# Hybrid decoder layer: inputs laid out transposed in memory, the transposed x requested by ScalarE's queue and the weights by SyncE's

### What is the reference?

```python
h = rmsnorm(x, attn_norm_g[l], NORM_EPS)
proj = h @ w_in[l]
u, q_swa, k_swa, v_swa, q_mem, gate_logits = jnp.split(proj, offs, axis=-1)
y_ssm = s5_branch(u, log_dt, a_re, a_im, b_re, b_im, c_re, c_im, ...)   # state-space, chunked
y_swa = swa_branch(q_swa, k_swa, v_swa, positions, ...)                 # rope, window 128
mem_h = rmsnorm(mem, mem_norm_g[l], NORM_EPS)
mk, mv = jnp.split(mem_h @ w_mem_kv[l], 2, axis=-1)
y_mem = mem_branch(q_mem, mk, mv, ...)
merged = (gates[:, :, 0] * (y_ssm @ w_br_ssm[l]) + gates[:, :, 1] * (y_swa @ w_br_swa[l])
          + gates[:, :, 2] * (y_mem @ w_br_mem[l]))
x = x + merged @ w_out[l]
x = x + moe_ffn(rmsnorm(x, ffn_norm_g[l], NORM_EPS), ...)               # 32 experts, 403 MB of weights
```

### Which lines change?

The host hands over x and mem a second time with channels first (`x_t`, `mem_t`), the small parameters as columns (`columns`), and the state-space b and c with states first (`b_c`). The kernel loads these straight into `hT`, `memT`, `gT_all`, `prmT` and the b/c tiles, and multiplies by the gain in place. The transposes of x, mem, the parameters and c are gone. ScalarE's queue requests the gains, `x_t` in three parts, and the parameters; SyncE's queue requests u, q0, then x itself, positions, q1, b/c, mem, kv, `mem_t`. The block qm moves ahead of mk and mv; ScalarE squares mem before it empties q1.

```diff
-    ["gparam"] + [f"xT{t}{h}" for t in range(TT) for h in range(2)]
-    + ["param", "u0", "u1", "q00", "q01", "cparam", "q10", "q11"]
...
+    [f"{name}{t}" for name in ("u", "q0", "q1", "kv", "qm", "mk", "mv") for t in range(TT)]
...
-BLOCKS = (["u", "q0", "q1", "kv", "mk", "mv", "qm"] + ...
+BLOCKS = (["u", "q0", "q1", "kv", "qm", "mk", "mv"] + ...
+XT_PARTS = (0, 1, 4, KD)
+PARTS = {"u": (0, 1, 2, 4)}
...
         @block.sync
-            for t in range(TT):
-                for h in range(2):
-                    sp.dma_start(xres[:, t, 512 * h:512 * h + 512],
-                                 x[P * t:P * t + P, 512 * h:512 * h + 512]).then_inc(x_in[t][h], 16)
             load_block(0)
             load_block(1)
             for t in range(TT):
+                sp.dma_start(xres[:, t, :], x[P * t:P * t + P, :]).then_inc(x_in[t], 16)
+            for t in range(TT):
                 sp.dma_start(posi[:, t:t + 1], positions[P * t:P * t + P].unsqueeze(1)).then_inc(posi_in, 16)
...
             load_block(2)
+            sp.dma_start(at(74, 2, 256), b_c[:, 0:2, :]).then_inc(bc_in, 16)
+            sp.dma_start(at(78, 2, 256), b_c[:, 2:4, :]).then_inc(cr_in, 16)
             sp.dma_start(mem_tm, mem.rearrange("(t p) n -> p t n", p=P)).then_inc(mem_in, 16)
...
             load_block(3)
+            sp.dma_start(memT, mem_t).then_inc(memT_in, 16)
+            load_block(4)
+            load_block(5)
...
         @block.scalar
+            act.dma_start(gT_all[:, :], columns[:, 0:24]).then_inc(gains_in, 16)
+            for i in range(3):
+                ks = slice(XT_PARTS[i], XT_PARTS[i + 1])
+                act.dma_start(hT[:, ks, :], x_t[:, ks, :]).then_inc(xT_in[i], 16)
+            act.dma_start(prmT[:, :], columns[:, 24:98]).then_inc(prm_in, 16)
...
+            for k in range(4, KD):
+                nc.scalar.mul(hT[:, k, :], hT[:, k, :], gT_all[:, k:k + 1]).then_inc(hT_high, 1)
+            act.wait_ge(prm_in, 16)
+
+            act.wait_ge(angle_ready, 1)
+            nc.scalar.activation(tb[:, 10:12, :], tb[:, 8:10, :], ACT.Sin).then_inc(sin_done, 1)
+
+            act.wait_ge(angle_ready, 2)
+            nc.scalar.activation(rope[:, 2:4, :, :], rope[:, 0:2, :, :], ACT.Sin).then_inc(sin_done, 1)
             for t in range(TT):
+                act.wait_ge(x_in[t], 16)
...
                 square(xres[:, t, :], t)
...
             for t in range(TT):
                 empty_scaled(f"q0{t}", q_tm[:, t, 0:512], 1, t)
...
             act.wait_ge(mem_in, 16)
             for t in range(TT):
                 act.wait_ge(sq_done, 2 + t)
                 square(mem_tm[:, t, :], 2 + t)
...
+            act.wait_ge(memT_in, 16)
+            for k in range(KD):
+                nc.scalar.mul(memT[:, k, :], memT[:, k, :], gT_all[:, 8 + k:9 + k]).then_inc(memT_ready, 1)
...
         @block.tensor
-            keep_clock(bank("xT00"), 16)
-            for t in range(TT):
-                for h in range(2):
-                    pe.wait_ge(x_in[t][h], 16)
-                    transposes(f"xT{t}{h}", ...)
+            keep_clock(bank("u0"), 8)
...
         @block.vector
+            dve.wait_ge(gains_in, 16)
+            for k in range(4):
+                if k < 2:
+                    dve.wait_ge(xT_in[k], 16)
+                V.tensor_scalar(hT[:, k, :], hT[:, k, :], gT_all[:, k:k + 1], None, ALU.mult).then_inc(hT_low, 1)
...
-            wait_emptied(dve, "param")
+            dve.wait_ge(prm_in, 16)
```

More of the change, by code:

```diff
@@ L90 @@
            "hT11": 4, "hT12": 2, "logit1": 5}
-BANK = {name: n % 8 for n, name in enumerate(JOBS)} | ROUTING
+BANK = {name: (n + 3) % 8 for n, name in enumerate(JOBS)} | ROUTING
 JOBS += list(ROUTING)
@@ L94 @@
 TURNS = [len([m for m in JOBS if BANK[m] == b]) for b in range(8)]
-BLOCKS = (["u", "q0", "q1", "kv", "mk", "mv", "qm"] + [f"gate{n}" for n in (2, 3, 0, 1, 4, 5)]
+BLOCKS = (["u", "q0", "q1", "kv", "qm", "mk", "mv"] + [f"gate{n}" for n in (2, 3, 0, 1, 4, 5)]
           + ["glu", "swa0", "swa1", "ssm", "mem", "out0", "out1"])
@@ L119, with hybrid_layer @@
 PAIR_AT = {(1, 0): 0, (2, -1): 4, (1, 1): 6, (2, 0): 10}
[L122 to L125, removed]
+def hybrid_layer(nc, x, x_t, mem, mem_t, positions, columns, b_c, w_in, ssm_d, w_glu_v, w_glu_g,
+                 swa_q_gain, swa_k_gain, swa_sinks, w_mem_kv,
                  w_br_ssm, w_br_swa, w_br_mem, w_out,
@@ L160, in hybrid_layer @@
         q_tm = at(8, TT, D)
-        mem_tm = at(16, TT, D)
+        mem_tm = at(66, TT, D)
         mk_tm = at(16, TT, 512)
@@ L186, in hybrid_layer @@
         c_re, c_im = at(78, PAIRS, GCH), at(79, PAIRS, GCH)
-        c_raw = at(80, 2, 2, P)
         roots = at(80, TT, P)
-        gprm = at(60, P)[0:8, :]
         uT = at(70, 8, 4, NCHUNK)
@@ L257, in hybrid_layer @@
         gT_all = sb("gT_all", [P, 24])
-        prm = early(90, P)
-        ldt_raw = early(48, 2)
         prmT = early(P, 74)
@@ L297, in hybrid_layer @@
         loaded = [sem(f"loaded{s}") for s in range(RING)]
-        u_part_in = [sem(f"u_part_in{i}") for i in range(3)]
-        x_in = [[sem(f"x_in{t}{h}") for h in range(2)] for t in range(TT)]
-        mem_in, gprm_in, roots_ready = sem("mem_in"), sem("gprm_in"), sem("roots_ready")
+        part_in = {name: [sem(f"{name}_part_in{i}") for i in range(3)] for name in PARTS}
+        x_in, xT_in = [sem(f"x_in{t}") for t in range(TT)], [sem(f"xT_in{i}") for i in range(3)]
+        hT_low, hT_high = sem("hT_low"), sem("hT_high")
+        mem_in, memT_in, memT_ready = sem("mem_in"), sem("memT_in"), sem("memT_ready")
+        gains_in, roots_ready = sem("gains_in"), sem("roots_ready")
         prm_in, bc_in, cr_in, posi_in, small_in, router_in = (
             sem("prm_in"), sem("bc_in"), sem("cr_in"), sem("posi_in"), sem("small_in"), sem("router_in"))
-        d_in, ldt_in, ldt_ready = sem("d_in"), sem("ldt_in"), sem("ldt_ready")
+        d_in = sem("d_in")
         late_in, gf_in, wr_in = sem("late_in"), sem("gf_in"), sem("wr_in")
@@ L400, in load_block @@
                     src = (wsw if name.startswith("swa") else wo)[:, :, n0:n0 + 512]
[L401 to L404, removed]
+                if name in PARTS:
+                    lo = PARTS[name]
+                    for i in range(3):
+                        sp.dma_start(slot8[:, lo[i]:lo[i + 1], :], src[:, lo[i]:lo[i + 1], :])\
+                            .then_inc(part_in[name][i], 16)
+                    slot8, src = slot8[:, lo[3]:KD, :], src[:, lo[3]:KD, :]
                 sp.dma_start(slot8, src).then_inc(loaded[n % RING], 16)
-            for t in range(TT):
-                for h in range(2):
-                    sp.dma_start(xres[:, t, 512 * h:512 * h + 512],
-                                 x[P * t:P * t + P, 512 * h:512 * h + 512]).then_inc(x_in[t][h], 16)
             load_block(0)
@@ L413, in _ @@
             for t in range(TT):
+                sp.dma_start(xres[:, t, :], x[P * t:P * t + P, :]).then_inc(x_in[t], 16)
+            for t in range(TT):
                 sp.dma_start(posi[:, t:t + 1], positions[P * t:P * t + P].unsqueeze(1)).then_inc(posi_in, 16)
-            for v, dst in ((ssm_b_re, b_re), (ssm_b_im, b_im)):
-                for h in range(2):
-                    sp.dma_start(dst[STATE * h:STATE * h + STATE, :, :],
-                                 v.rearrange("(q h) s c -> h s q c", h=2)[h]).then_inc(bc_in, 16)
             load_block(2)
+            sp.dma_start(at(74, 2, 256), b_c[:, 0:2, :]).then_inc(bc_in, 16)
+            sp.dma_start(at(78, 2, 256), b_c[:, 2:4, :]).then_inc(cr_in, 16)
             sp.dma_start(mem_tm, mem.rearrange("(t p) n -> p t n", p=P)).then_inc(mem_in, 16)
[L421 to L425, removed]
             load_block(3)
+            sp.dma_start(memT, mem_t).then_inc(memT_in, 16)
+            load_block(4)
+            load_block(5)
             for v, dst in ((swa_q_gain, gain_q), (swa_k_gain, gain_k), (swa_sinks, sink)):
@@ L436, in _ @@
                     sp.dma_start(u8[lo:lo + 16, :, :], u_tm[:, t, P * r:P * r + P]).then_inc(u8_in, 16)
-            for n in range(4, 10):
+            for n in range(6, 10):
                 load_block(n)
@@ L731, in square @@
                                      accum_out=ss[:, n:n + 1]).then_inc(sq_done, 1)
[L733 to L738, removed]
             def empty_scaled(name, dst, norm, col):
@@ L744, in empty_scaled @@
                 nc.scalar.mul(dst, bank(name), ss[:, col:col + 1]).then_inc(bank_free[BANK[name]], 1)
[L746 to L750, removed]
-            act.wait_ge(pool_step, 1)
-            nc.scalar.copy(gT_all[:, 8:24], half[:, :])
-            wait_emptied(act, "gparam")
-            for t in range(TT):
[L755 to L764, removed]
+            act.wait_ge(pool_step, 1)
+            nc.scalar.copy(at(90, 16), half[:, :])
+            act.wait_ge(gains_in, 16)
+            act.wait_ge(xT_in[2], 16)
+            for k in range(4, KD):
```

(99 more changed lines are left out.)

### What did one profiled run look like?

The page is one execution under the profiler, slowest core; times in us unless marked ns, Lnnn a source line. Parts: engine busy times, 40 slices in busy tenths (PEclk is TensorE's granted clock), DMA queues, the critical chain, the costliest instruction groups (busy, mean ns, idle before and its releaser), DMA issues.

```text
span 1250.7 us, 17208 instructions
## 1 busy us (share of the span) xinstructions
PE 1232.9 (99%) x7079; PEld 579.3 (46%) x7079; DVE 292.8 (23%) x692; ACT 223.6 (18%) x429; POOL 101.5 (8%) x222
## 2 busy tenths in 40 slices
PE   9999999999999999999999999999999999999997
PEld 5447888887534334343433334343433434343432
DVE  5976126313211021110101121010102111010101
ACT  3315447500211111110111111010111111010101
POOL 1294801100200000000000000000000000000000
PEclk9999999999999999999999999999999999999999
DMA  8832418276899999999999999999999999999996
GB/s 288 288 135 85 157 33 321 77 277 246 356 418 412 430 429 429 429 428 428 428 428 430 428 428 428 429 428 429 428 428 429 428 428 429 430 428 429 428 427 246
DMA packets 63999, 452.63 MB, mean 362 GB/s; under 512 B 15430, under 2 KB 17560, under 8 KB 38872
## 3 DMA queue, kind: packets, MB, share of 16 engines
q1 hardware_dynamic: 63488, 451.52, 87.8%
q10 hardware_dynamic: 472, 0.57, 0.1%
HBM read 448.79 MB, written 1.05 MB: 360 GB/s over the span
## 4 chain that ended last, share of the span: by engine, by line
PE 85%; DMA 8%; SPq 3%; DVE 1%; ACT 1%; POOL 1%; issue 0%; another core or an unknown queue 0%; ACTq 0%; DVEq 0%; POOLq 0%
PE ps L1493 32%; PE ps L1538 15%; PE ps L1244 10%; DMA arena<-in_w_mlp 8%; PE ps L1084 7%; PE ps L1554 4%; PE ps L1457 4%; PE ps L1519 2%; PE ps L1326 2%; PE ps L1507 2%; SPq L536 2%; SPq L446 2%; PE ps L1109 1%; PE ps L1069 1%; PE ps L1586 1%; PE ps L1514 1%
## 5 line engine op out<-in xcount | busy, mean ns | idle before, releaser
L1493 PE MATMUL ps<-arena 128*64 128x512 f32 x2048 | 466.6, 597 | 6.8 <-DMA arena<-in_w_mlp 6.8
L1493 PEld LDWEIGHTS ps<-arena 128*64 128x64 f32 x2048 | 138.4, 136 | 276.4 <-issue 265.3
L1538 PE MATMUL ps<-arena 128*64 128x512 f32 x1024 | 230.7, 597 | 0.8 <-DMA arena<-in_w_mlp 0.8
L2088 DVE TENSOR_SCALAR arena<-ps 128x512 f32<-128x512 f32 x32 | 22.1, 692 | 738.0 <-PE ps L1507 738.0
L1244 PE MATMUL ps<-arena 128*128 128x256 f32 x704 | 155.5, 380 | 0.5 <-ACT arena L832 0.5
L1244 PEld LDWEIGHTS ps<-arena 128*128 128x128 f32 x704 | 132.6, 190 | 20.9 <-issue 3.1
L1538 PEld LDWEIGHTS ps<-arena 128*64 128x64 f32 x1024 | 69.5, 136 | 147.7 <-issue 143.6
L1084 PE MATMUL ps<-arena 128*128 128x512 f32 x192 | 82.9, 592 | 0.0
L1457 PEld LDWEIGHTS ps<-arena 128*128 128x128 f32 x480 | 55.8, 191 | 24.3 <-issue 24.3
L959 ACT ACTIVATE arena<-arena 128x512 f32<-128x512 f32 x32 | 37.6, 1174 | 150.0 <-DVE arena L2088 150.0
L955 ACT COPY arena<-ps 128x512 f32<-128x512 f32 x32 | 18.8, 586 | 244.3 <-PE ps L1519 244.3
(11 more groups left out here) (211 smaller groups left out, 715.3 us busy)
## 6 DMA issues: line engine op xcount, KB each, us to landing
arena<-in_w_mlp SPq DMA_DIRECT2D x188, 2048.0 KB, 32.5
arena<-in_w_in SPq DMA_DIRECT2D x10, 2048.0 KB, 9.4
arena<-in_w_mlp SPq DMA_DIRECT2D x8, 1024.0 KB, 9.2
arena<-in_w_mem_kv SPq DMA_DIRECT2D x2, 2048.0 KB, 12.7
arena<-in_w_br_swa SPq DMA_DIRECT2D x2, 2048.0 KB, 12.2
arena<-in_w_out SPq DMA_DIRECT2D x2, 2048.0 KB, 8.3
arena<-in_w_br_ssm SPq DMA_DIRECT2D x1, 2048.0 KB, 7.6
arena<-in_w_br_mem SPq DMA_DIRECT2D x1, 2048.0 KB, 7.9
```

Source lines behind the costliest of these rows:

```text
L1493: ins = mm(ps[SLOTS * h:SLOTS * h + SLOTS, H0 + n, :], hgT[:, k, SLOTS * par:SLOTS * par + SLOTS], w[:, 512 * q:512 * q + 512], start=(k = ...
L1538: ins = mm(ps[SLOTS * o:SLOTS * o + SLOTS, b, :], src[:, r, :], w[:, 512 * o:512 * o + 512], start=(r == 0), stop=(r == KD - 1), skip_grou ...
```

### What were the times without the change?

| | before |
|---|---|
| median of 3 executions | 1251.77 us (1251.6 to 1253.09) |
| the profiled execution: its own time, its span | 1252.43 us, 1250.7 us |
| TensorE busy | 1232.9 us (99% of the span) |
| VectorE, ScalarE, GpSimd busy | 292.8, 223.6, 101.5 us |
| granted TensorE clock, mean | 0.999 of full speed |
| DMA, span 340 to 1100 us | 100% busy, 423 to 429 GB/s |
| chain that ended last | PE 85%, DMA 8%, SyncE's queue 3% |

### What was expected?

It took the chain of waits through VectorE, GpSimd and the Toeplitz copies as the bound, not TensorE; the product with the root moving from 107.61 to 110.5 us gave +3, less uncounted overlap +1.7: 1253.5 us, range 1247.0 to 1257.0.

### What happened to the run time?

Run time stayed within half a per cent, up by 0.17%.

The changed kernel takes 1254.55 us (median of 15, 1252.78 to 1256.88) against 1252.66 us for the kernel before on the same chips (median of 15, 1251.07 to 1254.48). The ratio is 1.0017, 95% interval 1.001 to 1.0024: 1.9 us slower. The profiled execution took 1256.70 us (span 1254.9 us), 2.15 us over its own median, while the profiled one of before (1252.43 us) lay near its median. So the traces show a larger difference (4.2 us of span) than the medians, and for sizes at the end the medians count.

The account below looks back on a forecast made before the run.

Parts of the forecast that it names:

- slower by over 0.2%: Whole kernel: outcome band given chance 0.36, beside within 0.2% at 0.35 and faster by over 0.2% at 0.29.
- The limit is VectorE: From 107 us: waits run through VectorE, GpSimd and 32 Toeplitz copies; TensorE has almost no slack, shifts arrive nearly whole.
- positions come late: Start of VectorE's chain: it waits for positions until 19.2 us; 1 MB more ahead makes them about 2 us later.
- the two engines take turns: Wide products: GpSimd's six start near 38 us instead of 55, do not overlap VectorE's; both tables end near 78 us.
- The term for TensorE: Up to the projections' end: first product near 5.6 us instead of 8.0, transposes removed, projections end about 5 us earlier.
- The term for the heads: After both tables VectorE's sums follow unhidden, so the heads start near 87 us instead of 83.45.
- that for the product with the root: VectorE's product of hT with the root, at 107.61 us before, was to come near 110.5 us.
- this discount: Final sum: +3 us, less something for overlap not counted, giving +1.7 us.
- The other side: Positions in time, engines overlapping better, most of TensorE's 5 us arriving: 1247.5 us; faster by over 0.2% had chance 0.29.

### Why the forecast held, and where its steps were off

The forecast was 1.7 us slower, at 1253.5 us, counted from 1251.77 us; measured was 1.9 us slower, at 1254.55 us, from 1252.66. The direction was right, and so was the mechanism: VectorE gets `positions` 3 us later, because 1 MB more is asked for ahead of them, and its products then meet those of GpSimd, so that it comes late to the product that TensorE waits for. With positions read in time the same kernel is 1.45 to 2.2 us faster than the one before. Some sizes were off in opposite directions, and that the total came within 0.2 us is in part luck. The forecast also gave "slower by over 0.2%" the largest chance, 0.36, while its own 1.7 us is 0.14%; measured were 0.17%.

**The limit is VectorE.** The step was that TensorE, though 99% busy, is not what ends the stretch behind the projections. In the changed kernel TensorE ended the projections at 104.46 us, 2.1 us earlier, and then stood 5.0 us for VectorE's product with the root. When that product was moved ahead, so that the 5.0 us wait vanished, the time did not fall (ratio 1.0015 against 1.0017): TensorE stood for the heads of qm and behind the Toeplitz copies instead. So it is VectorE's lateness that counts, and not one wait. The wait costs more than its own length, though: in the changed kernel's trace the granted clock was 0.50 from 111.5 to 118.4 us, after TensorE had stood from 109.1 us, and the 20 transposes behind the wait took 4.43 us instead of 2.40; with the product moved ahead, the trace has a wait of 2.8 us and 0.50 from 118.8 to 122.2 us behind it. The forecast had no term for the clock.

**Main cause: positions come late.** The step was that 1 MB more ahead of positions costs VectorE about 2 us. VectorE read them at 22.28 us instead of 19.21, 3.1 us later (21.6 to 21.7 us in two other traces with the same loads). SyncE's queue had 1 MB of x and 4 MB of weights ahead of them before and after; the added megabyte is `x_t`, on ScalarE's queue. With only the requests of positions and x swapped on SyncE's queue, so that 5 MB in all are asked for ahead again instead of 6, VectorE read them at 19.08 us and the kernel took 1250.97 us against 1252.42 before (0.9988, 0.9979 to 0.9997). With positions on ScalarE's queue, and x where the changed kernel had it, it read them at 16.43 us and the kernel took 1249.92 us against 1252.14 (0.9979, 0.997 to 0.9988). The first alone is 0.29% under the changed kernel, more than its whole loss of 0.17%. Both also make the two engines' products meet less (VectorE's six took 22.57 and 19.04 us instead of 34.61), so the two causes do not add up as separate sums. The Trainium skill, page "DMA: Bandwidth & Descriptors", section "Queues, rings and completion order", says that each DMA engine takes packets from its queue rows in turn, and within a row goes through the descriptors in order. That agrees with the 2.5 to 3.2 us that the swap within one queue gave, with the other queue's load the same in both runs, and with a megabyte on the other queue counting as much as one on the same.

**Second cause: the two engines take turns.** The step was that VectorE's and GpSimd's six wide products each would not overlap, once GpSimd starts near 38 us. It started at 39.95 us, and VectorE's stretch from the start of its copies of the root to the end of its tables grew from 17.2 us (37.13 to 54.32) to 39.9 us (40.04 to 79.94), with GpSimd's products at 6.05 to 6.7 us instead of 3.85. Both tables ended near 80 us, where the forecast had 78. By the trace this is 1.6 us of the 4.65 us by which VectorE started late on the heads of q, the rest being the late start (3.07 us for positions): most of what the taking in turn costs replaces VectorE's former wait for GpSimd. With only the squares of mem put back behind q1 the heads came 2.35 us earlier and the kernel took 1253.25 us, some 1.2 us under the changed kernel by the ratios, though the intervals overlap; the squares of mem moved ahead of q1 in the kernel before, and nothing else, gave 1.0004 (0.9994 to 1.0013). So this part is shown in the traces, and at the end only as about 1 us, at the edge of what could be resolved. The Trainium skill, page "SBUF — State Buffer", section "Who interferes with whom", says that VectorE and GpSimd share one pair of ports to SBUF under an exclusive lock, and that a VectorE instruction with two SBUF inputs contends for it with a GpSimd instruction that reads SBUF. The traces agree, with about 6.4 us for a 2304-element product that takes 2.6 alone, the sum of 2.6 and GpSimd's 3.85. By that page reductions never contend, and in the kernel before they took 0.69 us with GpSimd at work:

```profile
59.33 4.19 POOL L644 TENSOR_TENSOR arena<-arena 128x2048 f32<-128x2048 f32 x1
59.84 0.69 DVE L1839 TENSOR_REDUCE arena<-sq 128x8 f32<-128x512 f32 x1
```

**What was mis-sized.** The term for TensorE was: first product near 5.6 us, projections 5 us earlier. The first product came at 6.04 us instead of 8.00, yet the first block of projections, u, ended at 22.06 us, where it had ended before (21.95); of 5 us only the 2.1 us of the removed transposes came. Two things took the early start. The second part of `x_t` was scaled only at 9.47 us. And the first products ran at half speed: four took 3.48 us, while later ones took 0.43 us each. With positions on ScalarE's queue that part was there at 8.21 us and TensorE never waited inside the block, but its first six products took 0.86 us each and the block ended at 22.73 us. A factor of two is that between TensorE's two clock levels, and 2.3 to 2.7 us of idle stood ahead of the first product; the profile's granted clock reads 1.00 there, so that it was the clock is likely and not shown. As VectorE was the limit, the missing 3 us cost nothing in the changed kernel. They cap the other kernels: with positions by ScalarE's queue VectorE stood 1.5 us for TensorE, and the gain over the kernel before stops at 2.2 to 2.75 us.

The term for the heads was 87 us and came as 88.10, that for the product with the root 110.5 and came as 111.81. The forecast then took 1.3 us off a sum of 3 us for overlap that it had not counted. It had no row for that, and no such overlap showed: the trace has 4.2 us from the product with the root to the end. That this discount brought 3 to 1.7, beside a measured 1.9, is luck.

The trace's 4.2 us are larger than the medians' 1.9 us for reasons that the traces show in part. Some 0.6 us may be positions, which came that much later than in two other traces with the same loads (the second part of `x_t` landed 7.7 us after its request there, against 6.7 and 6.8 in those two). Some 1.0 us is the low clock, as an estimate: in two other traces the fourth group of 32 products started 8.03 us after ScalarE had the Toeplitz matrix, which here would be 152.99 us, and it started at 154.00. The 15 executions agree with a part for the clock: the three with the lowest mean granted clock, 0.996, are the three slowest (1256.14 to 1256.88 us), and the other twelve, at 0.997 to 0.999, took 1252.78 to 1255.97. The mean granted clock of the 15 is 0.9976, against 0.9986 and 0.9982 in 33 and 21 executions of the kernel before, so some of the 1.9 us may itself be the clock that falls where TensorE waits for VectorE; no run separates it.

**The other side.** The strongest way to a faster kernel was that positions come in time and most of TensorE's 5 us arrives, for 1247.5 us. That way is real once positions are moved: 1249.4 to 1251.0 us in the three kernels that did so, short of 1247.5. In their traces TensorE ended the projections 1.3 to 2.5 us earlier than in the kernel before, and not 5.

### What carries over to other kernels?

Taking work off an engine that is 99% busy is worth what the engine behind it can follow; look at the chain just behind the stretch that you shorten, and at what that chain's engine waits for first. When a bulk load is added, on whichever queue, list the small loads that are asked for behind it: 1 KB of positions came 3 us later for one more megabyte on the other queue, more than the 2.1 us that TensorE got out of all the removed transposes. And giving GpSimd its wide products earlier is no gain where VectorE has two-input products in the same stretch, as the two then take turns. Last, look at the granted clock behind a wait of TensorE before putting a price on it: here a wait of 5.0 us was followed by 4.2 us of work at half the clock.

### What did the runs show of the hardware?

- VectorE and GpSimd with wide two-input products at the same time alternate one for one: 6.0 to 6.8 us for each engine's product, the sum of 2.6 and 3.85 us or a bit off it. VectorE's one-input pass over 2304 elements was drawn in too: 4.89 to 5.55 us in the three runs where it met a product of GpSimd, 1.36 us in the others.
- Two requests of 1 KB in all held SyncE's queue for 6.7 us where five weight requests stood ahead of them, and two of 1 MB in all for 6.0 to 7.3 us in the same place; the request's own size did not set how long the queue stood.
- With 1 MB asked for by ScalarE's queue beside SyncE's weights, its three parts landed 4.2, 7.7 and 9.2 us after their request, against 3.8 us (median of four) for the 1 MB of x in the kernel before, which was asked for first.
- In the changed kernel's trace TensorE stood from 109.1 to 114.15 us; its granted clock was 0.50 from 111.5 to 118.4 us, so that 4.2 us of work ran at the lower level. In the trace with only the squares of mem put back, a wait of 2.3 us at the same place was not followed by a fall: 20 transposes took 2.40 us behind it.
